# The space of h as room for the mLSTM's convolution, v and o in a two-layer decoder trunk

### Which function is being tuned?

```python
def mixer_layer(h, pl, lw, pos, attend, st):
    c = split_cols(rmsnorm(h, g_norm) @ w_in)
    a_o = attend(a_q, a_k, a_v, a_iq, a_ik, a_iw)        # sparse softmax; the sample rows gather 256 keys and values of a cache
    r_o, ret_s = retention(r_q, r_k, r_v, ret_s)          # chunks of 128 tokens, a carried state
    qk, conv_buf = causal_conv(concat(m_q, m_k), conv_buf, conv_w, conv_b)   # 4 taps
    qk = silu(qk)
    i_pre, log_f = m_i + i_b, log_sigmoid(m_f + f_b)
    m_o, m_c, m_n, m_m = mlstm(m_q, m_k, m_v, i_pre, log_f, m_c, m_n, m_m)   # per chunk: cumsum of log_f, running max, exps
    m_out = head_norm(m_o * sigmoid(o), mg, True)
    g_o, gla_s = gla(g_q, g_k, g_v, log_a, gla_s)
    mixed = concat(a_out * silu(a_z), r_out * silu(r_z), m_out * silu(m_z), g_out * silu(g_z))
    h = h + mixed @ w_out
    return h + sigmoid(h @ ple_gw) * (pl @ ple_w), states
```

### What was edited?

While a layer's W_in is multiplied, h itself is not read. The change puts the mLSTM's q and k inputs, the convolution's output, v and o into the four quarters of h; layer 0 reads h back from x afterwards, layer 1 from a copy that it first stores to y (4160 KB). The convolution, the gates and the first chunk's scan then stand before the retention on VectorE and ScalarE. The scan and the exps of chunk c + 1 stand behind the operands of chunk c. Of the 46 items from the end of the retention to the mLSTM's last step, PLAN moves some: M.load and M.kq are gone, the mLSTM's first chunk has 5 and 3 in place of 2 and 2, its later chunks 7 in place of 6, and 17 in place of 12 stand beside its sample part. The 16 gathers of keys and the 16 of values, each in one run on GpSimd before, alternate in fours with items.

```diff
-PLAN += [("As.rows", 12), ("As.lt", 2), ("As.pt", 10), ("R.load", 12)]
+PLAN += [(f"As.r{_n}", _w) for _n, _w in enumerate((2, 2, 2, 1, 2, 3, 3))]
+PLAN += [("As.rows", 1), ("As.lt", 2), ("As.pt", 2), ("M.conv", 6), ("R.load", 6)]
 for _c in range(T // C):
     PLAN += [(f"R{_c}.in", 2), (f"R{_c}.out", 2)]
-PLAN += [("Rs.state", 10), ("Rs.normed", 0), ("M.tiles", 0), ("M.load", 6), ("M.kq", 4)]
+PLAN += [("Rs.state", 10), ("Rs.normed", 0)]
 for _c in range(T // C):
-    PLAN += [(f"M{_c}.in", 2), (f"M{_c}.more", 2), (f"M{_c}.out", 2)]
-PLAN += [("Ms.num", 12), ("Ms.normed", 0), ("in end", IN_ITEMS), ("G.logit", 6)]
+    PLAN += [(f"M{_c}.in", 2), (f"M{_c}.more", 2 if _c else 5), (f"M{_c}.out", 3)]
+PLAN += [("Ms.rows", 6), ("Ms.num", 12), ("Ms.normed", 0), ("in end", IN_ITEMS), ("G.logit", 6)]
...
+        hquarter = [h[:, 4 * i:4 * i + 4] for i in range(4)]
+        hwide = lambda i: hquarter[i].rearrange("p a j t -> p a (j t)")
+        gc = hquarter[0].rearrange("p a j t -> p (a j t)")[:, 0:7 * C].rearrange("p (x t) -> p x t", x=7)
...
+                ahead.upto("R0.in")
+                u_stored(sp, L, ROWS["m_z"] // P)
+                sp.dma_start(hwide(2), u_tiles(L, "m_v", 4)).then_inc(mlstm_v_landed, 16)
+                sp.wait_ge(act_done, act_at.at(L, "M.logf"))
+                sp.dma_start(flat(5, NMTAB), ins["mtab"]).then_inc(mlstm_v_landed, 16)
+                sp.wait_ge(dve_done, dve_at.at(L, "M.conv"))
+                sp.dma_start(outs["conv_s"][L], bufn[:, :, :, :].rearrange("p a j b -> p (a j b)")).then_inc(mlstm_conv_stored, 16)
...
+                ahead.upto("M0.in")
+                u_stored(sp, L, ROWS["m_o"] // P + 4)
+                sp.dma_start(hwide(3), u_tiles(L, "m_o", 4)).then_inc(mlstm_landed, 16)
                 sp.wait_ge(mix_stored, 16 * (MIXES * L + 2))
-                u_stored(sp, L, ROWS["m_o"] // P + 4)
+                sp.dma_start(wide(3), u_tiles(L, "m_z", 4)).then_inc(mlstm_landed, 16)
                 sp.wait_ge(ret_sample_stored, 16 * 1 * (L + 1))
-                for half in range(2):
-                    sp.dma_start(wide(0)[:, :, 3 + TH * half:3 + TH * half + TH], u_tiles(L, "m_q", 4)[:, :, HALF * half:HALF * half + TH]).then_inc(mlstm_landed, 16)
-                for i, name in ((2, "m_v"), (3, "m_z"), (4, "m_o")):
-                    sp.dma_start(wide(i), u_tiles(L, name, 4)).then_inc(mlstm_landed, 16)
-                sp.dma_start(flat(5, NMTAB), ins["mtab"]).then_inc(mlstm_landed, 16)
-                sp.dma_start(bufs[:, :, :, :].rearrange("p a j b -> p (a j b)"), ins["s_conv"][L]).then_inc(mlstm_landed, 16)
-                sp.dma_start(m0[0:H, :], ins["s_m"][L]).then_inc(mlstm_landed, 16)
-                ahead.upto("M.kq")
-                sp.wait_ge(dve_done, dve_at.at(L, "M.conv"))
-                sp.dma_start(outs["conv_s"][L], bufn[:, :, :, :].rearrange("p a j b -> p (a j b)")).then_inc(mlstm_conv_stored, 16)
+                sp.dma_start(flat(4), ins["s_c"][L]).then_inc(mlstm_c_landed, 16)
+                ahead.upto("M0.out")
+                rows(L, 6)
...
+                sp.wait_ge(dve_done, dve_at.at(L, "Ms.y"))
+                source = outs["y"] if L else ins["x"]
+                for g in range(4):
+                    sp.dma_start(h[:, 4 * g:4 * g + 4], source[:, 4 * g:4 * g + 4]).then_inc(h_back, 16)
...
+                u_stored(sp, L, ROWS["m_v"] // P)
+                sp.wait_ge(dve_done, dve_at.at(L, "squared"))
+                if L:
+                    sp.wait_ge(h_kept, 16 * L)
+                for half in range(2):
+                    sp.dma_start(hwide(0)[:, :, 3 + TH * half:3 + TH * half + TH], u_tiles(L, "m_q", 4)[:, :, HALF * half:HALF * half + TH]).then_inc(conv_landed, 16)
+                sp.dma_start(bufs[:, :, :, :].rearrange("p a j b -> p (a j b)"), ins["s_conv"][L]).then_inc(conv_landed, 16)
+                sp.dma_start(m0[0:H, :], ins["s_m"][L]).then_inc(conv_landed, 16)
...
+                if L:
+                    sp.wait_ge(dve_done, dve_at.at(L, "squared"))
+                    sp.dma_start(outs["y"], h[:, :, :, :]).then_inc(h_kept, 16)
...
                 for n in range(16):
                     gather(keys_gathered[n // 4], L, gathered(n), ins["cache_k"], rowi[:, n % 2 * B + n // 2:n % 2 * B + n // 2 + 1])
-                cuts.upto("As.rows")
+                    if n % 4 == 3:
+                        cuts.upto(f"As.r{n // 4}")
                 for n in range(16):
                     if n % 4 == 0:
                         pool.wait_ge(dve_done, dve_at.at(L, f"As.k{n // 4}"))
                     gather(values_gathered[n // 4], L, gathered(n), ins["cache_v"], rowi[:, n % 2 * B + n // 2:n % 2 * B + n // 2 + 1])
+                    if n % 4 == 3 and n < 15:
+                        cuts.upto(f"As.r{4 + n // 4}")
...
+            def gate_exps(L, c):
+                act.wait_ge(dve_done, dve_at.at(L, f"M{c}.scan"))
+                act.activation(gc[0:H, 4], gc[0:H, 2], ACT.Exp, bias=ms[0:H, c:c + 1], scale=-1.0)
+                act.activation(gc[0:H, 5], gc[0:H, 1], ACT.Exp, bias=ms[0:H, NCH + 1:NCH + 2])
+                act.activation(gc[0:H, 6], gc[0:H, 3], ACT.Exp, scale=-1.0).then_inc(act_done, act_at.step(f"M{c}.exp"))
+
+            def mlstm_gates(L):
+                y = hquarter[1]
                 act.wait_ge(dve_done, dve_at.at(L, "M.absf"))
                 act.activation(soft4, soft4, ACT.Exp, scale=-1.0).then_inc(act_done, act_at.step("M.ef"))
                 act.wait_ge(act_done, act_at.at(L, "M.ef"))
                 act.activation(soft4, soft4, ACT.Ln, bias=1.0).then_inc(act_done, act_at.step("M.logf"))
-                act.activation(slot[3], slot[3], ACT.Silu)
+                cuts.upto("M.conv")
                 act.wait_ge(dve_done, dve_at.at(L, "M.conv"))
                 for a in range(4):
-                    last = act.activation(slot[1][:, a], slot[1][:, a], ACT.Silu, bias=pr("cb", a, a + 1))
+                    last = act.activation(y[:, a], y[:, a], ACT.Silu, bias=pr("cb", a, a + 1))
                 last.then_inc(act_done, act_at.step("M.silu"))
-                cuts.upto("M.kq")
+                gate_exps(L, 0)
...
+                    if c == 0:
+                        act.wait_ge(mlstm_landed, 16 * 2 * (L + 1))
+                        act.activation(slot[3], slot[3], ACT.Silu).then_inc(act_done, act_at.step("M.z"))
                     cuts.upto(f"M{c}.more")
+                    if c + 1 < NCH:
+                        gate_exps(L, c + 1)
                     root(L, f"M{c}", f"M{c}")
                     cuts.upto(f"M{c}.out")
...
+                    if c == 1:
+                        pe.wait_ge(act_done, act_at.at(L, "rows6"))
                     for a in range(4):
-                        pe.transpose(pA[:, a * P:a * P + P], slot[2][:, a, j, x], ident)
+                        pe.transpose(pA[:, a * P:a * P + P], hquarter[2][:, a, j, x], ident)
...
+                    if c:
+                        pe.wait_ge(dve_done, dve_at.at(L, f"M{c - 1}.gated"))
...
+                gate_scan(L, 0)
...
+                    if c + 1 < NCH:
+                        gate_scan(L, c + 1)
+                    if c == 0:
+                        dve.wait_ge(act_done, act_at.at(L, "M.z"))
+                        gain(slot[3], "mg")
...
+                dve.wait_ge(h_back, 16 * 4 * (L + 1))
...
+                mlstm_gates(L)
                 retention(L)
                 mlstm(L)
...
```

More of the change, by code:

```diff
@@ L98 @@
     _at = min(_at + _n, OUT_ITEMS if _name[0] == "G" else IN_ITEMS) if _name != "out end" else OUT_ITEMS + NQ
-    _at = max(_at, {"As.idx": NQ * GROUP_TILES["A"] + 2, "As.pt": NQ * GROUP_TILES["R"], "M.tiles": NQ * GROUP_TILES["M"] + 2}.get(_name, 0))
+    _at = max(_at, {"As.idx": NQ * GROUP_TILES["A"] + 2, "As.pt": NQ * GROUP_TILES["R"], "M0.in": NQ * GROUP_TILES["M"] + 2}.get(_name, 0))
     PLAN_END[_name] = _at
@@ L264, in trunk @@
         gke = lambda c: flat(4, 2080)[:, c % 2 * 896:c % 2 * 896 + 896]
-        gc = flat(0, 7 * C).rearrange("p (x t) -> p x t", x=7)
+        hquarter = [h[:, 4 * i:4 * i + 4] for i in range(4)]
+        hwide = lambda i: hquarter[i].rearrange("p a j t -> p a (j t)")
+        gc = hquarter[0].rearrange("p a j t -> p (a j t)")[:, 0:7 * C].rearrange("p (x t) -> p x t", x=7)
         soft4 = flat(5, 2080)[0:H, 768:768 + N].rearrange("p (j t) -> p j t", j=2)
@@ L331, in trunk @@
         mlstm_landed, mlstm_rows_landed, mlstm_c_landed = sem("mlstm_landed"), sem("mlstm_rows_landed"), sem("mlstm_c_landed")
+        conv_landed, mlstm_v_landed, h_kept, h_back = (sem(x) for x in ("conv_landed", "mlstm_v_landed", "h_kept", "h_back"))
         gla_landed, gla_state_landed, mix_landed = sem("gla_landed"), sem("gla_state_landed"), sem("mix_landed")
@@ L500, in mlstm @@
                 for a in range(H):
[L501 to L507, removed]
+                    lanes = slice(a, H * B, H)
```

(61 more changed lines are left out.)

### Where does the old version spend its time?

The page is one execution under the profiler, slowest core; times in us unless marked ns, Lnnn a source line. Parts: engine busy times, 40 slices in busy tenths (PEclk is TensorE's granted clock), DMA queues, the critical chain, the costliest instruction groups (busy, mean ns, idle before and its releaser), DMA issues.

```text
span 3193.2 us, 55835 instructions
## 1 busy us (share of the span) xinstructions
PE 2778.3 (87%) x21122; PEld 2654.9 (83%) x21122; DVE 1350.7 (42%) x2542; ACT 947.2 (30%) x1732; POOL 1286.7 (40%) x1077
## 2 busy tenths in 40 slices
PE   8899788789958779999998997887997776998997
PEld 7899687768957779899998997777797776998997
DVE  3269365403243443243413884553134334431434
ACT  4222222212222243233422223221223223322432
POOL 5345233644422423244453552237444223332442
PEclk9999799899978889999999998888998778899998
DMA  5323322552611433233343333126434115232332
GB/s 188 109 88 115 131 76 64 168 172 89 205 45 51 141 105 86 84 96 92 90 132 96 106 118 124 60 66 200 154 106 168 53 53 179 63 98 87 90 92 96
DMA packets 180787, 346.33 MB, mean 108 GB/s; under 512 B 21040, under 2 KB 38208, under 8 KB 176240
## 3 DMA queue, kind: packets, MB, share of 16 engines
q1 hardware_dynamic: 174320, 318.46, 32.3%
q0 software_dynamic: 6272, 25.17, 2.4%
HBM read 294.42 MB, written 49.14 MB: 108 GB/s over the span
## 4 chain that ended last, share of the span: by engine, by line
PE 71%; DVE 11%; DMA 5%; ACT 4%; issue 3%; SPq 2%; DVEq 2%; POOL 1%; ACTq 0%; POOLq 0%
PE gp L1084 57%; PE gp L1446 2%; DVE xl L1494 1%; PE pC L1374 1%; PE pC L1292 1%; DMA tA<-tmp_usr 1%; DMA raw<-in_w_in 1%; PE pC L1396 1%; POOL wl L668 1%; PE pD L1165 1%; PE pD L1167 1%; PE pA L1170 1%; DVE on L1525 1%; DVEq L2027 1%; PE pC L1342 1%
## 5 line engine op out<-in xcount | busy, mean ns | idle before, releaser
L668 POOL TENSOR_TENSOR wl<-raw,wh 128x512 fp32r<-128x512 f32 x752 | 1026.8, 1371 | 1661.9 <-ACT wh L751 1635.5
L1084 PE MATMUL gp<-xh,wh 128*128 128x260 f32 x6016 | 1266.8, 293 | 110.3 <-POOL wl L668 73.4
L1084 PE MATMUL gp<-xl,wh 128*128 128x260 f32 x6016 | 1242.3, 289 | 0.0
L1084 PE MATMUL gp<-xh,wl 128*128 128x260 f32 x6016 | 1240.2, 289 | 0.0
L1084 PEld LDWEIGHTS gp<-xh,wh 128*128 128x128 f32 x6016 | 965.9, 196 | 123.0 <-issue 79.6
L1084 PEld LDWEIGHTS gp<-xl,wh 128*128 128x128 f32 x6016 | 960.9, 195 | 0.0
L1084 PEld LDWEIGHTS gp<-xh,wl 128*128 128x128 f32 x6016 | 958.3, 195 | 0.0
L751 ACT ACTIVATE wh<-raw 128x512 fp32r<-128x512 f32 x752 | 471.1, 631 | 1311.0 <-PE gp L1084 1223.3
L676 POOL TENSOR_TENSOR ub<-ub,rr 128x520 f32<-128x520 f32 x124 | 165.2, 1332 | 0.0
L757 ACT ACTIVATE ub<-gp 128x520 f32<-128x520 f32 x124 | 74.4, 600 | 228.9 <-PE gp L1084 228.9
L2109 DVE TENSOR_TENSOR ub<-ub,sl 128x520 f32<-128x520 f32 x32 | 32.7, 1021 | 216.1 <-ACT ub L1043 216.1
(11 more groups left out here) (412 smaller groups left out, 2578.1 us busy)
## 6 DMA issues: line engine op xcount, KB each, us to landing
raw<-in_w_in SPq DMA_DIRECT2D x496, 256.0 KB, 3.2
raw<-in_w_out SPq DMA_DIRECT2D x128, 256.0 KB, 3.0
raw<-in_w_gate SPq DMA_DIRECT2D x128, 256.0 KB, 3.0
out_u<-ub SPq DMA_DIRECT2D x124, 260.0 KB, 3.4
sl<-out_u SPq DMA_DIRECT2D x28, 1040.0 KB, 10.7
sl<-tmp_usr SPq DMA_DIRECT2D x24, 256.0 KB, 7.7
h<-in_x SPq DMA_DIRECT2D x4, 1040.0 KB, 9.0
tmp_mix<-sl SPq DMA_DIRECT2D x4, 1040.0 KB, 5.1
```

The lines of the kernel that those rows point to most:

```text
L668: pool.tensor_tensor(wl[s][:, :, :], raw[s][:, :, :], wh[s][:, :, :].bitcast(F32), ALU.subtract)\
L1084: last = pe.matmul(gp[q][:, j, 0:HALF], w[s][:, k, :], x[:, k0 + k, j, :], start=(start and k == 0 and w is wh and x is xh), stop=(stop an ...
```

### How long did it take before?

| | |
|---|---|
| measured, median of 3 (lowest to highest) | 3201.72 us (3194.23 to 3208.66) |
| the profiled execution, its time / its span | 3195.07 us / 3193.2 us |
| TensorE busy | 2778.3 us (87%) |
| GpSimd busy | 1286.7 us (40%) |
| VectorE busy | 1350.7 us (42%) |
| ScalarE busy | 947.2 us (30%) |
| mean granted TensorE clock | 0.916 of full |
| DMA, mean over the span | 108 GB/s |
| the chain that ended last | TensorE 71%, VectorE 11%, DMA 5%, ScalarE 4% |

### Faster or slower?

Faster: a run takes 2.5% less time than it did.

The kernel after takes 3118.24 us (median of 4 runs, 3116.92 to 3125.28), the kernel before 3200.77 us: a ratio of 0.9753 (95% interval 0.9734 to 0.9773), 82.5 us less. The profiled execution of after has a span of 3123.5 us and was the slowest of its four runs; that of before has 3193.2 us. The two profiles are 69.7 us apart, and what is read from them adds up to that, not to 82.5 us.

A forecast was written before the change was run, and what follows sets the result against it. The prediction took TensorE to bound the kernel, with waits around the mLSTM. Gains of 125 us, less 24 us for the copies of h and 10 us for the retention's delay, gave 91 us off: 3111 us, between 3065 and 3165 us.

The forecast's parts named there:

- Step 1: At the mLSTM's chunks: nine tenths of TensorE's 71.9 us of waits for the gates' exps go, 65 us off.
- Step 2: With less idle time before them, some items run at the high clock in place of 0.8: about 14 us off.
- Step 3: Gather stage, 25 us of 86 lost, mostly waits for wl: gathers in fours save 15 us a layer, 30 us.
- Step 4: The mLSTM's sample part: five more items hide its chain, 8 us a layer, 16 us off.
- Step 5: Copies of h on the weights' queue: 8 us a layer, as much for layer 1's store, 24 us added.
- Step 6: Start of the retention: the convolution may push its first step back by 5 us a layer, 10 us added.
- The rival way to a slower kernel: Copies of h block weights fully, convolution delays retention 25 us in both layers, half the gains lost: 3240 us; slower 0.06.

### Why was the prediction right, and where its sum was not?

The prediction was 3111 us, 91 us off, from six terms; measured were 3118.2 us, 82.5 us off. The direction and the total came out; the terms only in part, and that the total came so near is partly luck. An item, below, is a quarter of a tile of W_in, 24 matmuls; m_o and m_z are the mLSTM's inputs o and z; wl is the low part of the weights, which GpSimd makes.

**The main cause.** TensorE no longer waits ahead of the mLSTM and hardly inside it, and more of its work there runs at the high clock. In the profiled executions the two stretches from the first gather of keys to the end of the mLSTM's sample part became 90.5 us shorter together: 67.6 us of idle time and 22.9 us of busy time for the same matmuls. Of TensorE's waits in them, those for exps fell by 71.9 us to none, those for a chunk's normed output by 23.4 us; a new wait for m_o and m_z took 23.6 us, and those for wl grew by 7.8 us. Three parts of the change make this, each shown by undoing it in the kernel after: the scan and exps of the next chunk behind the operands of the present one (48.9 us slower without), the seventh item beside a chunk (35.5 us slower with six, the three items of a layer then standing beside the sample part) and the convolution, gates and first scan ahead of the retention (37.3 us slower behind it). The sum of the three is more than the whole gain: they need each other. The look-ahead alone, in the kernel before, gave 25.7 us.

| a chunk of the mLSTM, both layers | 6 items | 7 items |
|---|---|---|
| scan and exps in turn | 39.1 to 39.5 us, clock 0.80 to 0.81 | 39.2 to 40.7 us, clock 0.84 to 0.85 |
| one chunk ahead | 33.0 to 36.0 us, clock 0.83 to 0.90 | 31.0 to 33.4 us, clock 0.90 to 1.00 |

(Chunks before the last one; with 7 items and with six items in the changed PLAN only the second and third, as the first holds 16. Six items in turn: the kernel before; six items ahead: the kernel before with the look-ahead, and the kernel after with six items.) With the scans in turn a chunk gets a little longer by the seventh item; with the look-ahead it gets shorter by it, by about 3 us on average. At six items TensorE still waits 4 us for the chunk's end after each chunk; the seventh item covers that wait, then none of any size is left, and most of the chunk runs at the high clock. The Trainium skill, page TensorE: Matmul & The Clock Gate, section HAM oscillation — how this bites in real kernels, tells of waits that throttle the engine so that the work after each starts at the low clock; the trace agrees, with 34.4 us of TensorE's work in a chunk of layer 0 where a wait of 5 us stands and 30.4 us for the same matmuls where none does.

**Step 1, the waits for exps (65 us of 71.9 off): right in kind, incomplete.** All 71.9 us went. But a wait of 11.8 us a layer took their place in the first chunk, for m_o and m_z, which the prediction did not see: both loads stand behind the weights up to item 210 on the DMA queue. The retention's result left the slot that m_z needs at 817.8 us (its store's issue, layer 0), but the two loads were issued only at 851.5 us. That gives back 23.6 us.

**A wait that the prediction left out.** TensorE also waited for each chunk's normed output, 40.9 us over the kernel before, and the prediction has no term for it. It fell to 17.4 us. This is the work of the items moved beside the chunks: the wait is 41.0 us with the look-ahead alone, 32.8 us in the kernel after with six items a chunk, and 17.2 us in the kernel after with the scans put back. The two omissions, 23.6 us lost and 23.5 us won, cancel by chance.

**Step 2, the clock (14 us): too small.** The busy time of TensorE in the two stretches fell by 22.9 us; with the gathers in fours alone it fell by 6.7 us. With the scans and exps put back into their own chunk TensorE waits 29.7 us for exps again, and in the six chunks behind the first its own work takes 18.6 us more for the same matmuls (206.0 against 187.4 us); over both stretches it takes 13.6 us more.

**Step 3, the gathers (30 us): somewhat too large, 23.2 us when made alone.** With only the gathers changed, the waits for wl in the 86 us behind the first gather fell from 18.1 us to 10.8 us in layer 0, and from 16.8 to 9.1 in layer 1; part of the rest is the clock (0.96 in place of 0.86 and 0.90 in place of 0.84 there). The prediction read its 25 us of idle time, "most of it" waits for wl, from 560 to 646 us; in that stretch only one wait for wl stands, 9.5 us. From the first gather on, 576 to 662 us, it is 18.1 of 20.4 us.

**Step 4, the sample part (16 us off): missed.** From the transposes at its start to those at its end it took 48.7 and 47.1 us in the two layers with 12 items before, and 71.2 and 71.3 us with 17 items after. Ten items in a row take 28.8 us at full clock, so five more are worth 14.4 us, and the part is 8.1 and 9.8 us worse. Without the copies of h it took 61.8 and 63.5 us, 1.3 us better and 2.0 us worse than before: there was next to nothing to win, and the reload of h (counted in step 5) came on top. In the kernel after TensorE waits 17.5 us there for wl in layer 0 and 18.3 us in layer 1, against 8.8 and 8.1 us before and 8.8 and 9.5 us without the copies. The DMA queue in the kernel before shows why more items hide nothing (start, us, what):
```profile
1057.23 0.33 SPq L408 DMA_DIRECT2D raw<-in_w_in  x1
...
1069.08 0.60 SPq L503 DMA_DIRECT2D att<-tmp_kq  x1
...
1080.18 11.49 SPq L408 DMA_DIRECT2D raw<-in_w_in  x4
```
For 22.6 us no weights are issued, as some 30 other transfers are, most of them small and 0.6 to 0.7 us apart. TensorE's wait is for the weights behind them, and an item whose weights have not landed cannot fill it. (No run moved these transfers, so this is read from the rows and not tested.) The prediction took the 20 us of idle time from 1066 to 1123 us for this part's; 11 of them lie behind its end at 1106 us.

**Step 5, the copies (24 us): a little too small, 28.6 us in the kernel before and 29.1 us in the kernel after.** About 10 us for each of three copies, though the load of weights behind a copy takes some 17 us: 16.85 us behind the 4160 KB store, which itself took 16.9 us to land, and 16.9 us behind the reload in layer 0 of the kernel before with the copies added. The raw buffers and their splits, filled ahead, carry TensorE over the rest; at the store it waits 9.1 us. Of the DMA issues of the kernel after (KB each, us to landing):
```profile
h<-in_x SPq DMA_DIRECT2D x8, 1040.0 KB, 8.9
...
out_y<-h SPq DMA_DIRECT2D x1, 4160.0 KB, 16.9
```
and of the chain of waits in layer 1, behind that store (start, us, what):
```profile
1591.61 16.85 DMA raw<-in_w_in
1608.48 0.64 ACT wh L772
1609.15 0.62 POOL wl L686
1609.90 36.30 PE gp L1114 x288
```
One load of weights, which else lands in 3.2 us, takes 16.85 us. The page DMA: Bandwidth & Descriptors of the Trainium skill, section Queues, rings and completion order, says that on each engine the descriptors of such a queue are consumed in ring order; the trace agrees, with 16.85 us for the load behind the store.

**Step 6, the retention's delay (10 us): right.** From the last transpose of the sparse attention's sample part to that of the retention's, 38 items, it took 147.5 us before and 152.8 us after in layer 0, 148.5 and 153.0 us in layer 1: 9.8 us. With the convolution and the gates put back behind the retention it took 147.1 and 146.8 us.

**The rival way to a slower kernel** had the copies block the weights fully and the convolution hold up the retention by 25 us a layer. Neither happened: 29 us and 10 us in all. Its figure of about 3240 us also lies below its own parts: half of the 125 us, three copies of 20 us and twice 25 us make 3249 us at the least.

**What stays open.** The profiled execution of the kernel after loses 22.0 us between the two layers' stretches (1067.2 against 1045.2 us). The copies explain 11 (measured alone). Some 13 us more stand in layer 1's index and attention stage, 478 us in place of 465 with the same work, at a clock of 0.89 in place of 0.93. Not all of this need be the change's: kernels with the same instructions in this stretch took 1055.5 us (gates behind the retention), 1058.4 us (scans put back) and 1065.4 us (six items a chunk), and without the copies it took 1056.3 us. No run shows why. This execution was also the slowest of four (3125.28 us). By how much a move of the loads of m_o and m_z ahead of the weights would shorten the first chunk was not tried.

### What carries over to other kernels?

Where a chain on other engines runs beside TensorE's bulk work, find both how long the chain is and how much bulk work stands beside it, and change them together. Shortening the chain pays fully only once the last wait of a few microseconds is covered (25.7 us alone, 48.9 us as the last step); one more item beside a chunk made the chunk about 3 us shorter, not 3 us longer. Bulk work hides a wait only if its own weights do not stand behind what is waited for: in the sample part five more items a layer won nothing. A buffer that is borrowed and refilled costs what its copies hold back on the weights' queue, here about 10 us for 4 MB; so price it by a run with the copies alone.

### What did the hardware show that was not expected?

The clock is lower where short waits stand. In the kernel before, chunks with one wait of about 4 us for exps and one of 3 to 4 us for the chunk's end ran at a mean granted clock of 0.80 to 0.81; with one of the two left, 0.83 to 0.90. With waits of at most 1.3 us three of four chunks ran at 0.95 to 1.00; the fourth, in layer 1, had 0.90, although its two waits were 0.8 and 0.7 us: it stood at 0.50 from 2448 to 2452 us, with TensorE busy in all 4 us. The mean mixes two levels, 1.2 and 2.4 GHz. Groups of two 260-column matmuls of the kernel before, right after a stop and 4.5 us later (start, us):
```profile
837.76 0.64 PE L1084 MATMUL gp<-xh,wl 128*128 128x260 f32 x2
...
838.20 0.64 PE L1084 MATMUL gp<-xh,wh 128*128 128x260 f32 x2
...
842.24 0.40 PE L1084 MATMUL gp<-xh,wl 128*128 128x260 f32 x2
...
842.48 0.40 PE L1084 MATMUL gp<-xh,wh 128*128 128x260 f32 x2
```
They follow each other by 0.44 us at the low level and by 0.24 us at the high one.
